# Narrower triangular inversions, squares summed before one matmul, and routers in column groups in a one-core encoder kernel

## The chip, the cores and the metric

One core of one Trainium2 chip runs the whole program. The metric is the device time of one execution in microseconds (us), taken as the median of several executions. One further execution was profiled; its trace gives every duration used below.

## What is computed

The program is a two-layer encoder trunk on 512 tokens with model width 1024, all in float32. The parts that matter here, cut from the reference:

```
def rms_norm(x, gain):
    return x * rsqrt(mean(x * x) + 1e-6) * gain
# layer 0: gated delta rule (4 heads) and RWKV-7 (8 heads) side by side; layer 1: HGRN2
m = a_low + eye(CHUNK)
sol = triangular_solve(m, rhs, lower=True, unit_diagonal=True)
# each layer: x += mixer(rms(x)); x += xattn(rms(x), rms(mem)); x += hmoe(rms(x))
group_logits = x @ w_group + b_group      # 4 groups
expert_logits = x @ w_expert + b_expert   # 16 experts
```

The delta rule and RWKV-7 each need the inverses of unit triangular matrices. The kernel works in chunks of 128 tokens, so one matrix is 128 x 128, and there are four chunks.

## The kernel before

Activations lie transposed: 8 tiles of 128 features x 512 tokens (`xT`, `hT`, `proj`). Large projections are split into high and low parts: `project_split_pe` runs three matmuls (L292 to L294) for each of 8 feature tiles and each half of a 256-column weight block, so 48 matmuls a block. VectorE (DVE) rounds a block to `w_hi` (L250), GpSimd (POOL) makes `w_lo` from it (L262), and the block's matmuls wait for that. The order on every engine is written out by hand; semaphores join the engines.

**Norms.** ScalarE (ACT) squares eight tiles into `work` (L170). `norm_pe` (L182) multiplies each by a matrix of ones and accumulates the eight products in one bank; ACT makes `rstd` of it (L176, L177). This is done for the input (norm 0), for the memory (256 tokens), and ahead of each cross attention. At the start the order on TensorE (PE) is: first projection block, norm 0, `rates_pe` (L567, eight matmuls with 8 stationary columns), second block.

**Routers.** Ahead of each MoE, `router_pe` takes the tokens as stationary operand: for each of 8 feature tiles four matmuls with 20 moving columns (L1972) and four with one column of ones for the squares (L1976). Two tiles are done after the second and the third output block and four after the last. Then ACT makes `rcol` (L2263, L2264), DVE does the routing in about 60 small steps from L1788 on, and PE meanwhile transposes the tokens (L1987). In layer 0 `v1_pe` (L1686) comes next on PE, then the rows picked by `L2034`.

**Inversions.** `inv_pe`, `inv_act`, `inv_dve` and `inv_pool` double the size of the inverted blocks in levels 1 to 6, for two groups g (four chunks each) at a time. One level is: X = C T (L376, four matmuls a group), from level 2 on the transposes of T (L384), a copy of X (L412) and of the transposed T (L418) by ACT, the product of the two (L395), and T minus it by DVE (L447). POOL masks the next C (L432). Up to level 5 T, X and their transposes have only two blocks of 64 x 64 on the diagonal that are not zero. Level 6 joins these blocks with 64 x 64 matmuls (L379, L398). There are two such rounds for the delta heads and four for the RWKV heads; in the latter, `slot_pe` of the heads before is put between the groups. A float32 matmul is two PE instructions in the trace, one of L292 to L294 or a transpose is one.

Of the kernel before, what the change touches and what calls it, by code (L numbers as in the profile page):

```python
# [17 lines left out]
ALU = mybir.AluOpType  # L18
ACT = mybir.ActivationFunctionType
AX = mybir.AxisListType  # L20
# [27 lines left out]
NCONST = C_EPS + 4  # L48
# [21 lines left out]
def build(nc, wst, moe13, moe2, par_d, con_d, x_d, mem_d, out_d, rows_d, mem1_d, v1_d):  # L70
    ctx = ExitStack()
    with ctx:
# [106 lines left out]
        def norm_pe(pe, k, n, tiles=range(DT)):  # L179
            for t in tiles:  # L180
                pe.wait_ge(S("norm_squared"), DT * k + t + 1)
                mm = nc.tensor.matmul(bank[7][:, 0:n], ones, work[:, t, 0:n], start=(t == 0), stop=(t == DT - 1))  # L182
            if t == DT - 1:
                mm.then_inc(S("norm_summed"), 1)
# [176 lines left out]

        def inv_pe(pe, r, bufs, between=None):

            for li in range(7):
                for g, (MT, Tt, TT, X, Cm) in enumerate(bufs):
# [8 lines left out]
                    for c in range(CH):  # L374
                        if li < 6:
                            mm = nc.tensor.matmul(bank[g][:, c * P:c * P + P], chunks(Cm)[:, c, :], chunks(Tt)[:, c, :],  # L376
                                                  start=True, stop=True)
                        else:
                            mm = nc.tensor.matmul(chunks(bank[g])[LOWER, c, UPPER], chunks(Cm)[UPPER, c, LOWER],  # L379
                                                  chunks(Tt)[UPPER, c, UPPER], start=True, stop=True)  # L380
                    mm.then_inc(S(f"inv_x_ready{g}"), 1)
                    if li > 1:
                        for c in range(CH):
                            mm = nc.tensor.transpose(bank[4 + g][:, c * P:c * P + P], chunks(Tt)[:, c, :], ident)  # L384
                        mm.then_inc(S(f"inv_turned{g}"), 1)
                if between and li:
                    between(2 * li - 2)
                for g, (MT, Tt, TT, X, Cm) in enumerate(bufs):
# [4 lines left out]
                    for c in range(CH):  # L393
                        if li < 6:
                            mm = nc.tensor.matmul(bank[2 + g][:, c * P:c * P + P], chunks(TT)[:, c, :], chunks(X)[:, c, :],  # L395
                                                  start=True, stop=True)
                        else:
                            mm = nc.tensor.matmul(chunks(bank[2 + g])[UPPER, c, LOWER], chunks(X)[LOWER, c, UPPER],  # L398
# [5 lines left out]
        def inv_act(act, r, bufs, between=None):  # L404
            for g, (MT, Tt, TT, X, Cm) in enumerate(bufs):
                act.wait_ge(S(f"inv_turned{g}"), 6 * r + 1)
                nc.scalar.activation(Tt, bank[2 + g][:, :], ACT.Copy).then_inc(S(f"inv_t{g}"), 1)
            for li in range(1, 7):
                for g, (MT, Tt, TT, X, Cm) in enumerate(bufs):
                    act.wait_ge(S(f"inv_x_ready{g}"), 6 * r + li)  # L410
                    if li < 6:
                        nc.scalar.activation(X, bank[g][:, :], ACT.Copy).then_inc(S(f"inv_x{g}"), 1)  # L412
                    else:
                        nc.scalar.activation(chunks(X)[LOWER, :, UPPER], chunks(bank[g])[LOWER, :, UPPER],
                                             ACT.Copy).then_inc(S(f"inv_x{g}"), 1)
# [23 lines left out]
        def inv_dve(dve, r, bufs, between=None):  # L439
            for li in range(1, 7):  # L440
                if between:
                    between(2 * li - 2)
                for g, (MT, Tt, TT, X, Cm) in enumerate(bufs):
                    dve.wait_ge(S(f"inv_tct_ready{g}"), 6 * r + li)
                    if li < 6:
                        dve.wait_ge(S(f"inv_t{g}"), 6 * r + li)
                        nc.vector.tensor_tensor(Tt, Tt, bank[2 + g][:, :], ALU.subtract).then_inc(S(f"inv_t{g}"), 1)  # L447
                    else:
                        dve.wait_ge(S(f"inv_tt{g}"), 7 * r + li)
                        top = chunks(TT)[UPPER, :, LOWER]  # L450
                        nc.vector.tensor_tensor(top, top, chunks(bank[2 + g])[UPPER, :, LOWER],
# [70 lines left out]
        def delta_prep_act(act, step):  # L522

            act.wait_ge(S("a_db"), 3)
# [32 lines left out]
        def rates_dve(dve):  # L557

            gain = gains("mix", 0).unsqueeze(2).broadcast_to([P, DT, 8])
            nc.vector.tensor_tensor(wdb, par[:, PC["wdb"]:PC["wdb"] + 64].rearrange("p (k n) -> p k n", k=DT), gain,  # L560
                                    ALU.mult).then_inc(S("a_db"), 1)
# [868 lines left out]
        def hgrn_pool(pool):  # L1430

            pool.wait_ge(S("tile_free1"), 2 + B_KV1)
            nc.gpsimd.memset(X_keys, 0.0).then_inc(S("zero_set"), 1)
            pool.wait_ge(S("zero_set"), 1)
# [178 lines left out]
        def xattn_pe(pe, L):  # L1613
# [38 lines left out]
            queries(0)  # L1652
# [95 lines left out]
        first_rows = con[:, C_ROW:C_ROW + 2 * P]  # L1748
        rcol, lnc = small[:, 952:956], small[:, 956:960]
# [26 lines left out]
        def gained_dve(dve, L):  # L1776

            for t in range(DT):
                b, half = first_xa[L] + 12 + t // 2, t % 2
                drain(dve, b, 1, [half], lambda h, i, n, bk: nc.vector.tensor_tensor(xT[:, t, :], xT[:, t, :], bk[:, :], ALU.add))  # L1780
# [3 lines left out]
        def moe_dve(dve, step, L):  # L1784
            bge = par[:, PC["bge"] + 20 * L:PC["bge"] + 20 * L + 20]
            dve.wait_ge(S("m_logits"), 2 * L + 1)
            dve.wait_ge(S("norm_rstd"), N_FFN[L] + 1)
            step(nc.vector.tensor_tensor(lg, bank[4][:, 0:80].rearrange("p (t n) -> p t n", n=20), bc3(rcol, 20), ALU.mult))  # L1788
# [23 lines left out]
            dve.wait_ge(S("m_exp"), L + 1)  # L1812
# [6 lines left out]
            dve.wait_ge(S("m_logits"), 2 * L + 2)  # L1819
# [146 lines left out]
        def router_pe(pe, L, tiles):  # L1966

            wge = par[:, PC["wge"] + 160 * L:PC["wge"] + 160 * L + 160].rearrange("p (k n) -> p k n", k=DT)
            for k in tiles:
                pe.wait_ge(S("norm_done"), DT * WHOLE[N_FFN[L]] + k + 1)  # L1970
                for t in range(CH):
                    lg_mm = nc.tensor.matmul(bank[4][:, 20 * t:20 * t + 20], chunks(hF[:, k, :])[:, t, :], wge[:, k, :],  # L1972
                                             start=(k == 0 and t == 0), stop=(k == DT - 1), skip_group_check=True)
                pe.wait_ge(S("norm_squared"), DT * N_FFN[L] + k + 1)
                for t in range(CH):
                    mm = nc.tensor.matmul(bank[7][:, t:t + 1], chunks(work[:, k, :])[:, t, :], ones[:, 0:1],  # L1976
                                          start=(k == 0 and t == 0), stop=(k == DT - 1), skip_group_check=True)
# [512 lines left out]
```

## Time and profile before

| | |
|---|---|
| median of 3 executions | 1894.85 us (1885.63 to 1896.58) |
| the profiled execution | 1891.77 us, its span 1889.8 us |
| TensorE busy | 1718.2 us (91% of the span) |
| VectorE, ScalarE, GpSimd busy | 890.4, 504.8, 477.8 us |
| mean granted clock of TensorE | 0.948 of full speed |

The span is the time from the first to the last instruction of the core; 1.97 us of the profiled execution lie outside it. A share of the span says how long an engine was at work, not that the end of the program waited for it. The granted clock is a fraction of 2.4 GHz.

### The profile page before, as it was taken

How to read it: one execution, taken by the hardware profiler on the slowest of the kernel's cores; microseconds unless marked ns; L12 is line 12 of the kernel's file. 1: busy time of each engine (PE TensorE's matmuls, PEld its weight loads, DVE VectorE, ACT ScalarE, POOL GpSimd, SP SyncE). 2: the span in 40 equal slices, each digit the busy share in tenths (PEclk: the TensorE clock that was granted, in tenths of full speed). 3: DMA queues.
4: the chain of work that ended last, by engine and by line, in shares of the span. 5: the costliest groups of instructions: out<-in, count | busy, mean ns of one | idle time of the engine just before them, and what ended most of it. 6: DMA issues, size and time to landing. Idle time of an engine off the chain costs nothing.

```text
span 1889.8 us, 21738 instructions
## 1 busy us (share of the span) xinstructions
PE 1718.2 (91%) x8260; PEld 1288.6 (68%) x8260; DVE 890.4 (47%) x1391; ACT 504.8 (27%) x876; POOL 477.8 (25%) x291
## 2 busy tenths in 40 slices
PE   7999987689987999999999699989987999799994
PEld 4778776388875878787444478868884777654443
DVE  2878674654455313522222242779993353312223
ACT  4242234544332200310000220535442122100002
POOL 1434341044313003101000123437562222100001
PEclk9999888799999999979999799999998999799997
DMA  5222800000002342234999523221112221359984
GB/s 210 73 84 89 282 8 1 0 1 2 1 1 89 112 140 83 89 134 175 370 361 368 226 89 111 89 89 45 46 46 89 89 89 45 154 212 364 365 325 156
DMA packets 42977, 250.62 MB, mean 133 GB/s; under 512 B 3984, under 2 KB 8080, under 8 KB 25232
## 3 DMA queue, kind: packets, MB, share of 16 engines
q1 hardware_dynamic: 30448, 202.84, 29.2%
q0 software_dynamic: 7696, 29.36, 4.4%
q10 hardware_dynamic: 4752, 17.30, 2.2%
q8 instruction: 55, 0.90, 0.2%
q14 instruction: 26, 0.21, 0.0%
HBM read 206.50 MB, written 41.42 MB: 131 GB/s over the span
## 4 chain that ended last, share of the span: by engine, by line
PE 77%; DVE 12%; ACT 4%; issue 4%; DMA 1%; POOL 1%; DVEq 0%; ACTq 0%; SPq 0%; POOLq 0%
PE banks L2009 12%; PE banks L292 10%; PE banks L294 10%; PE banks L293 10%; PE banks L2019 6%; PE banks L376 3%; PE banks L395 2%; PE banks L223 2%; PE banks L2034 2%; PE banks L220 1%; PE banks L384 1%; PE banks L2026 1%; PE banks L182 1%; PE banks L1480 1%; PE banks L1626 1%
## 5 line engine op out<-in xcount | busy, mean ns | idle before, releaser
L262 POOL TENSOR_TENSOR w_lo<-ring,w_hi 128x2048 fp32r<-128x2048 f32 x49 | 230.9, 4713 | 579.8 <-DVE w_hi L250 541.1
L292 PE MATMUL banks<-x_hi,w_hi 128*128 128x512 f32 x864 | 349.1, 404 | 19.7 <-DVE x_lo L277 15.3
L294 PE MATMUL banks<-x_hi,w_lo 128*128 128x512 f32 x864 | 341.0, 395 | 0.0
L293 PE MATMUL banks<-x_lo,w_hi 128*128 128x512 f32 x816 | 322.2, 395 | 0.0
L2009 PE MATMUL banks<-ring,proj 128*128 128x512 f32 x512 | 226.4, 595 | 0.0
L292 PEld LDWEIGHTS banks<-x_hi,w_hi 128*128 128x128 f32 x864 | 165.3, 191 | 60.9 <-DVE w_lo L240 16.6
L294 PEld LDWEIGHTS banks<-x_hi,w_lo 128*128 128x128 f32 x864 | 164.8, 191 | 35.2
L293 PEld LDWEIGHTS banks<-x_lo,w_hi 128*128 128x128 f32 x816 | 156.2, 191 | 34.8 <-issue 2.4
L2009 PEld LDWEIGHTS banks<-ring,proj 128*128 128x128 f32 x512 | 94.9, 190 | 109.3 <-issue 107.1
L345 DVE TENSOR_TENSOR proj<-banks,rstd 128x512 f32<-128x512 f32 (+1 forms) x78 | 53.4, 688 | 189.8 <-PE banks L294 166.5
L2110 POOL DMA_INDIRECT proj<-sorted_rows,smalli x16 | 15.5, 971 | 403.3 <-ACTq L1948 399.0
L2019 PE MATMUL banks<-ring,work 128*128 128x512 f32 x256 | 115.1, 592 | 0.0
L2019 PEld LDWEIGHTS banks<-ring,work 128*128 128x128 f32 x256 | 47.4, 190 | 53.6 <-issue 53.6
L1882 DVE TENSOR_TENSOR work<-work,banks 128x256 f32<-128x256 f32 x32 | 13.5, 421 | 148.4 <-ACT work L1934 148.4
L1934 ACT ACTIVATE work<-banks 128x256 f32<-128x256 f32 x32 | 12.3, 383 | 262.1 <-PE banks L2009 262.1
L432 POOL TENSOR_TENSOR ring<-ring,con 128x512 f32<-128x512 f32 x28 | 35.8, 1278 | 168.0 <-ACT ring L910 114.1
L1480 PE MATMUL banks<-work,ring 128*128 128x128 f32 x448 | 61.9, 284 | 15.3 <-DVE work L1296 9.2
L1480 PEld LDWEIGHTS banks<-work,ring 128*128 128x128 f32 x448 | 58.3, 197 | 23.5 <-issue 19.2
L250 DVE CAST w_hi<-ring 128x2048 fp32r<-128x2048 f32 x52 | 63.4, 1219 | 7.8 <-DMA ring<-in_wst 7.7
L432 POOL TENSOR_TENSOR hT<-hT,con 128x512 f32<-128x512 f32 x35 | 51.1, 1465 | 62.7 <-DVE hT L610 42.1
L170 ACT ACTIVATE work<-xT 128x512 f32<-128x512 f32 x40 | 23.6, 625 | 128.6 <-DVE xT L1780 94.2
L1890 DVE COPY proj<-banks 128x512 f32<-128x512 f32 x32 | 22.1, 691 | 64.6 <-PE banks L2019 64.6
(430 smaller groups left out, 2900.6 us busy)
## 6 DMA issues: line engine op xcount, KB each, us to landing
ring<-in_wst SPq DMA_DIRECT2D x69, 1024.0 KB, 4.9
ring<-in_moe SPq DMA_DIRECT2D x32, 2048.0 KB, 9.5
ring<-in_moe SPq DMA_DIRECT2D x32, 1024.0 KB, 11.6
sorted_rows<-proj ACTq DMA_DIRECT2D x32, 512.0 KB, 9.3
proj<-sorted_rows SPq DMA_DIRECT2D x28, 512.0 KB, 4.4
sorted_rows<-con POOLq DMA_DIRECT2D x1, 12288.0 KB, 54.7
xT<-in_x SPq DMA_DIRECT2D x4, 512.0 KB, 8.6
proj<-in_wst SPq DMA_DIRECT2D x2, 1024.0 KB, 7.9
```

The costliest lines, as they stand in the source:

```text
L223: mm = nc.tensor.matmul(bk[:, 0:n], w[:, k, h * P:h * P + P], src[:, k, 0:n], start=(k == 0), stop=(k == DT - 1))
L250: nc.vector.tensor_copy(w_hi[side(b)][:, :], ring[:, b % RING, :]).then_inc(S("w_high"), 1)
L262: nc.gpsimd.tensor_tensor(w_lo[side(b)][:, :], ring[:, b % RING, :], w_hi[side(b)][:, :], ALU.subtract).then_inc(S("w_split"), 1)
L292: nc.tensor.matmul(bk[:, :], wh[:, t, sl], x_hi[:, t, :], start=(t == 0), stop=False)
L293: nc.tensor.matmul(bk[:, :], wh[:, t, sl], low[:, t, :], start=False, stop=False)
L294: mm = nc.tensor.matmul(bk[:, :], wl[:, t, sl], x_hi[:, t, :], start=False, stop=(t == DT - 1))
L345: return nc.vector.tensor_tensor(tile_at(proj, base, i, b, h, first), bk[:, :], rstd, ALU.mult)
L376: mm = nc.tensor.matmul(bank[g][:, c * P:c * P + P], chunks(Cm)[:, c, :], chunks(Tt)[:, c, :], start=True, stop=True)
L432: nc.gpsimd.tensor_tensor(chunks(Cm), chunks(MT), over4(lvl[li]), ALU.mult).then_inc(S(f"inv_c{g}"), 1)
L1480: mm = nc.tensor.matmul(sbk[u % 3][:, c * P:c * P + P], chunks(k)[:, c, :], chunks(q)[:, c, :], start=True, stop=True)
L2009: mm = nc.tensor.matmul(bank[2 + u][:, :], xgT[u][:, k, :], w13[u][:, k, :], start=(k == 0), stop=(k == DT - 1))
L2019: mm = nc.tensor.matmul(ybank[u][half][:, :], hidT[u][:, a, :], w2e[u][:, a, half * T:half * T + T], start=(a == 0), stop=(a == 1))
```

## The change

- The moving operands T and X of levels 1 to 5 are stored as 64 columns a chunk (the upper block over the lower one), and so are the products. The transposes of T then have a stationary operand of 64 columns and give 64 partitions x 128 columns; ACT copies their two halves to the two diagonal blocks with two instructions in place of one.
- The eight tiles of squares are added up on DVE (seven adds) and one ones-matmul takes the sum. In layer 1 that matmul also moves behind the first query block (`fx + 8`), and DVE's adds stand ahead of its rounding of block `fx + 9`. At the start the rates move ahead of norm 0.
- Router: the 32 stationary columns are weights, the 512 tokens move; feature tile k writes to the 32 partitions of quarter k mod 4. The four partial sums are copied (`lgT`), transposed and added by one reduction on DVE. The rates are done likewise and folded by one matmul with a constant. The squares of the routers are added on DVE, tiles 0 to 6, and tile 7 is added by the matmul.
- GpSimd doesn't wait for its own fill of `X_keys`.

The diff, cut to its core:

```diff
-        def norm_pe(pe, k, n, tiles=range(DT)):
+        def add_squares_dve(dve, k, n, tiles):
             for t in tiles:
-                pe.wait_ge(S("norm_squared"), DT * k + t + 1)
-                mm = nc.tensor.matmul(bank[7][:, 0:n], ones, work[:, t, 0:n], start=(t == 0), stop=(t == DT - 1))
+                dve.wait_ge(S("norm_squared"), DT * k + t + 1)
+                if t > 1:
+                    dve.wait_ge(S("norm_added"), ADDS[k] + t - 1)
+                nc.vector.tensor_tensor(work[:, 0, 0:n], work[:, 0, 0:n], work[:, t, 0:n], ALU.add).then_inc(S("norm_added"), 1)
+        def norm_pe(pe, k, n):
+            pe.wait_ge(S("norm_added"), ADDS[k] + DT - 1)
+            nc.tensor.matmul(bank[7][:, 0:n], ones, work[:, 0, 0:n], start=True, stop=True).then_inc(S("norm_summed"), 1)
...
+        def blocks64(ap):
+            return ap[:, 0:CH * 64].rearrange("p (c n) -> p c n", n=64)
...
-                            mm = nc.tensor.matmul(bank[g][:, c * P:c * P + P], chunks(Cm)[:, c, :], chunks(Tt)[:, c, :],
+                            mm = nc.tensor.matmul(blocks64(bank[g])[:, c, :], chunks(Cm)[:, c, :], blocks64(Tt)[:, c, :],
                                                   start=True, stop=True)
...
-                            mm = nc.tensor.transpose(bank[4 + g][:, c * P:c * P + P], chunks(Tt)[:, c, :], ident)
+                            mm = nc.tensor.transpose(bank[4 + g][UPPER, c * P:c * P + P], blocks64(Tt)[:, c, :], ident)
...
-                            mm = nc.tensor.matmul(bank[2 + g][:, c * P:c * P + P], chunks(TT)[:, c, :], chunks(X)[:, c, :],
+                            mm = nc.tensor.matmul(blocks64(bank[2 + g])[:, c, :], chunks(TT)[:, c, :], blocks64(X)[:, c, :],
                                                   start=True, stop=True)
...
-                        nc.scalar.activation(X, bank[g][:, :], ACT.Copy).then_inc(S(f"inv_x{g}"), 1)
+                        nc.scalar.activation(blocks64(X), blocks64(bank[g]), ACT.Copy).then_inc(S(f"inv_x{g}"), 1)
...
-                        nc.scalar.activation(TT, bank[4 + g][:, :], ACT.Copy).then_inc(S(f"inv_tt{g}"), 1)
+                        for half in HALVES:
+                            ins = nc.scalar.activation(chunks(TT)[half, :, half], chunks(bank[4 + g])[UPPER, :, half], ACT.Copy)
+                        ins.then_inc(S(f"inv_tt{g}"), 1)
...
-                        nc.vector.tensor_tensor(Tt, Tt, bank[2 + g][:, :], ALU.subtract).then_inc(S(f"inv_t{g}"), 1)
+                        nc.vector.tensor_tensor(blocks64(Tt), blocks64(Tt), blocks64(bank[2 + g]),
+                                                ALU.subtract).then_inc(S(f"inv_t{g}"), 1)
...
             for k in range(DT):
-                mm = nc.tensor.matmul(bank[6][0:8, :], wdb[:, k, :], xT[:, k, :], start=(k == 0), stop=(k == DT - 1))
+                quarter = slice(32 * (k % 4), 32 * (k % 4) + 32)
+                mm = nc.tensor.matmul(bank[6][quarter, :], small[:, 888 + 8 * k:920 + 8 * k], xT[:, k, :], start=(k < 4), stop=(k >= 4))
             mm.then_inc(S("a_db"), 1)
+        def rates_fold_pe(pe):
+            pe.wait_ge(S("a_db"), 3)
+            nc.tensor.matmul(bank[6][0:8, :], con[:, C_FOLD:C_FOLD + 8], W[9], start=True, stop=True).then_inc(S("a_db"), 1)
...
             for k in tiles:
+                quarter = slice(32 * (k % 4), 32 * (k % 4) + 32)
                 pe.wait_ge(S("norm_done"), DT * WHOLE[N_FFN[L]] + k + 1)
-                for t in range(CH):
-                    lg_mm = nc.tensor.matmul(bank[4][:, 20 * t:20 * t + 20], chunks(hF[:, k, :])[:, t, :], wge[:, k, :],
...
+                mm = nc.tensor.matmul(bank[4][quarter, :], par[:, base + 20 * k:base + 20 * k + 32], hF[:, k, :],
+                                      start=(k < 4), stop=(k >= 4))
+            if k < DT - 1:
+                return
+            mm.then_inc(S("m_logits"), 1)
+            pe.wait_ge(S("norm_added"), ADDS[N_FFN[L]] + DT - 2)
+            for i, sq in enumerate((work[:, 0, :], work[:, DT - 1, :])):
+                if i:
+                    pe.wait_ge(S("norm_squared"), DT * N_FFN[L] + DT)
...
+            mm.then_inc(S("norm_summed"), 1)
+            pe.wait_ge(S("m_exp"), 2 * L + 1)
+            for t in range(CH):
+                mm = nc.tensor.transpose(bank[5][:, t * P:t * P + P], lgT[:, t * P:t * P + P], ident)
+            mm.then_inc(S("m_logits"), 1)
...
             project_split_pe(pe, B_IN, 1, 0)
+            rates_pe(pe)
             pe.wait_ge(S("con_in"), 16)
             norm_pe(pe, 0, T)
-            rates_pe(pe)
+            rates_fold_pe(pe)
...
-                        if b > 0:
-                            norm_pe(pe, N_XAT[1], T, [2 * b - 2, 2 * b - 1])
-                    norm_pe(pe, N_XAT[1], T, [DT - 2, DT - 1])
                     pe.wait_ge(S("mem_in"), 144)
+                    project_split_pe(pe, fx + 8, 1, K_XQ[1])
+                    norm_pe(pe, N_XAT[1], T)
...
-                    if b > 0:
-                        router_pe(pe, L, [2 * b - 2, 2 * b - 1])
-                router_pe(pe, L, [DT - 2, DT - 1])
+                    if b == 2:
+                        router_pe(pe, L, range(4))
+                router_pe(pe, L, range(4, DT))
...
                     split_stream_dve(dve, K_XQ[1], gains("xat", 1))
+                    add_squares_dve(dve, N_XAT[1], T, range(1, DT))
                 high_part(dve, 0, fx+9)
```

On ACT, `lgT` is copied after the eight squares and ahead of `rcol`, and the partial rates (`W[9]`) after the squares of norm 0 and ahead of `rstd`. In `gained_dve` the add of tile t - 1 stands ahead of the drain of tile t, from t = 2 on.

## Rows read from the trace of the kernel before

**Rows 1.** The page: shares of the span by engine in the chain that ended last.

```profile
PE 77%; DVE 12%; ACT 4%; issue 4%; DMA 1%; POOL 1%; DVEq 0%; ACTq 0%; SPq 0%; POOLq 0%
```

**Rows 2.** Timeline of the start: start us, us, engine, line, operation, count.

```profile
18.01 4.60 POOL L262 TENSOR_TENSOR w_lo<-ring,w_hi 128x2048 fp32r<-128x2048 f32 x1 [17.57 <-DVE w_hi L250]
...
26.01 7.03 PE L182 MATMUL banks<-work,con 128*128 128x512 f32 x16
32.97 7.03 PE L567 MATMUL banks<-xT,small 128*8 128x512 f32 x16
```

**Rows 3.** Timeline of TensorE where two column halves are written in turn.

```profile
572.27 0.32 PE L970 MATMUL banks<-work,proj 128*64 128x128 f32 x1
572.28 0.32 PE L970 MATMUL banks<-proj 128*64 128x128 f32 x1
```

**Rows 4.** The chain that ended last, layer 1's attention norm: start us, us, what.

```profile
1489.99 3.43 PE banks L182 x8
```

**Rows 5.** The same chain at the end of layer 1's last block and in its router.

```profile
1621.61 0.23 PE banks L294
1621.83 0.80 PE banks L1972 x8
1622.63 0.88 PE banks L1976 x8
1632.26 0.25 DVE small L1788
```

**Rows 6.** Windows of 9 and 4 us: busy time and granted clock (PEclk).

```profile
834.00:843.00 9.00, 9.00 (x44) 9.00 (x44) 0.00 (x0) 0.00 (x0) 0.00 (x0) 0.50 1.01 429
324.00:328.00 4.00, 1.39 (x10) 1.20 (x11) 3.07 (x7) 3.65 (x5) 0.00 (x0) 1.00 0.02 4
```

**Rows 7.** Timeline of TensorE in one inversion level with nothing put between.

```profile
386.62 1.06 PE L376 MATMUL banks<-hT 128*128 128x128 f32 x8
387.52 0.60 PE L384 MATMUL banks<-con,hT 128*128 128x128 f32 x4
387.95 1.06 PE L395 MATMUL banks<-ring 128*128 128x128 f32 x8
388.95 1.13 PE L395 MATMUL banks<-hT,ring 128*128 128x128 f32 x8
```

**Rows 8.** Timeline of TensorE: 64 moving columns, and changes of shape.

```profile
430.51 0.56 PE L951 MATMUL banks<-proj,work 128*128 128x64 f32 x4
430.91 0.33 PE L376 MATMUL banks<-ring 128*128 128x128 f32 x1
404.76 0.66 PE L384 MATMUL banks<-con,ring 128*128 128x128 f32 x4
405.35 0.32 PE L379 MATMUL banks<-hT 64*64 64x64 f32 x2
```

**Rows 9.** Timeline: a VectorE operation under a GpSimd one.

```profile
576.51 4.70 POOL L262 TENSOR_TENSOR w_lo<-ring,w_hi 128x2048 fp32r<-128x2048 f32 x1 [38.74 <-ACT w_hi L246]
576.78 4.98 DVE L1026 SCALAR_TENSOR_TENSOR proj<-proj,par 128x512 f32<-128x512 f32 x1
```

**Rows 10.** Timeline of layer 1 ahead of its second query block.

```profile
1492.10 5.39 DVE L277 SCALAR_TENSOR_TENSOR x_lo<-xT,par,x_hi 128x512 fp32r<-128x512 f32 x8 [1.38 <-ACT x_hi L271]
1497.41 1.22 DVE L250 CAST w_hi<-ring 128x2048 fp32r<-128x2048 f32 x1
1498.70 4.61 POOL L262 TENSOR_TENSOR w_lo<-ring,w_hi 128x2048 fp32r<-128x2048 f32 x1 [27.45 <-DVE w_hi L250]
```

**Rows 11.** Groups of instructions by line and shape: count, busy us, mean ns, idle before.

```profile
L447 DVE TENSOR_TENSOR hT<-hT,banks 128x512 f32<-128x512 f32 x30 | 20.2, 685 | 7.9 <-PE banks L395 7.6
L451 DVE TENSOR_TENSOR ring<-ring,banks 64x256 f32<-64x256 f32 x12 | 4.9, 412 | 5.0 <-PE banks L398 4.8
L418 ACT ACTIVATE ring<-banks 128x512 f32<-128x512 f32 x60 | 35.6, 593 | 2.4 <-PE banks L384 2.4
```

**Rows 12.** Timeline of the first delta round: a level's first matmuls behind VectorE.

```profile
236.65 1.13 PE L376 MATMUL banks<-hT 128*128 128x128 f32 x8 [0.79 <-DVE hT L447]
```

More of the change, by code:

```diff
@@ L406, in inv_act @@
                 act.wait_ge(S(f"inv_turned{g}"), 6 * r + 1)
-                nc.scalar.activation(Tt, bank[2 + g][:, :], ACT.Copy).then_inc(S(f"inv_t{g}"), 1)
+                for half in HALVES:
+                    ins = nc.scalar.activation(blocks64(Tt)[half, :, :], chunks(bank[2 + g])[half, :, half], ACT.Copy)
+                ins.then_inc(S(f"inv_t{g}"), 1)
             for li in range(1, 7):
@@ L417, in inv_act @@
                         act.wait_ge(S(f"inv_turned{g}"), 6 * r + li)
-                        nc.scalar.activation(TT, bank[4 + g][:, :], ACT.Copy).then_inc(S(f"inv_tt{g}"), 1)
+                        for half in HALVES:
+                            ins = nc.scalar.activation(chunks(TT)[half, :, half], chunks(bank[4 + g])[UPPER, :, half], ACT.Copy)
+                        ins.then_inc(S(f"inv_tt{g}"), 1)
                 if between:
@@ L559, in rates_dve @@
             gain = gains("mix", 0).unsqueeze(2).broadcast_to([P, DT, 8])
+            nc.vector.memset(small[:, 952:976], 0.0)
             nc.vector.tensor_tensor(wdb, par[:, PC["wdb"]:PC["wdb"] + 64].rearrange("p (k n) -> p k n", k=DT), gain,
@@ L1650, in out @@
                 mm.then_inc(S("x_out"), 1)
-            queries(0)
+            if L == 0:
+                queries(0)
             queries(1)
@@ L1748, in build @@
         first_rows = con[:, C_ROW:C_ROW + 2 * P]
+        lgT = W[12]
         rcol, lnc = small[:, 952:956], small[:, 956:960]
@@ L2227, in _ @@
             split_stream_act(act, 0, gains("mix", 0), lambda t: act.wait_ge(S(f"x_in{t // 2}"), 16))
-            norm_act(act, step, 0, xT, T)
+            square_act(act, 0, xT, T)
+            act.wait_ge(S("a_db"), 2)
+            nc.scalar.activation(W[9], bank[6][:, :], ACT.Copy).then_inc(S("a_db"), 1)
+            rstd_act(act, step, 0, T)
             mixer0_act(act, step)
@@ L2261, in _ @@
                 square_act(act, N_FFN[L], xT, T, lambda t: act.wait_ge(S(f"tile_free{t % 2}"), 2 + fx + 12 + t // 2 + 1))
+                act.wait_ge(S("m_logits"), 3 * L + 1)
+                nc.scalar.activation(lgT, bank[4][:, :], ACT.Copy).then_inc(S("m_exp"), 1)
                 act.wait_ge(S("norm_summed"), N_FFN[L] + 1)
@@ L2325, in _ @@
             high_part(dve, 0, B_IN + 1)
+            add_squares_dve(dve, 0, T, range(1, DT))
             dve.wait_ge(S("con_in"), 16)
             drain_scaled(dve, 0, B_IN, 1, 0)
-            dve.wait_ge(S("a_db"), 2)
+            dve.wait_ge(S("a_db"), 4)
             nc.vector.tensor_tensor(t8, bank[6][0:8, :], rstd[0:8, :], ALU.mult).then_inc(S("a_db"), 1)
@@ L2339, in _ @@
                 if L == 0:
+                    add_squares_dve(dve, N_MEM, M, range(1, DT))
                     drain_residual(dve, B_AOUT, 2, 0)
@@ L2349, in _ @@
                     drain_copies("dve", dve, fx, 4, 1, proj, 0, M)
+                    add_squares_dve(dve, N_XAT[0], T, range(1, DT))
                     drain_copies("dve", dve, fx + 4, 2, 1, proj, 8, 256)
```

45 lines of the change are left out of this document (22 added, 23 removed).

## The prediction

> **What bounds the kernel now.** I read the page's chain first: three quarters of the time that led to the end is TensorE's [rows 1], and it is spread over projections, inversions, norms and routers, so a matmul taken away is worth its time where nothing else is late behind it. Then I read each place that the edit touches: the timeline of the start, the chain through norms and routers, one inversion level, and the clock in windows. The reader is to see three kinds of place. At the start and in the middle of the projections TensorE never rests, and norms and rates lie on the path in full [rows 2, 4]. Behind the last output block the router's small matmuls fill TensorE, and VectorE's routing starts only when the last of them is through ACT [rows 5]. In an inversion level of the RWKV heads the matmul groups follow each other without a gap [rows 7]; in the delta rounds TensorE waits up to 0.8 us a level for VectorE's subtraction [rows 12].
>
> **Terms, against the profiled 1891.77 us** (span 1889.8 and 1.97 around it; it is 3.1 us below the median of the runs).
>
> **1. Start.** Eight 512-column float32 matmuls take from 26.01 to 32.97, the eight of the rates until 40.0 [rows 2], 0.435 us an instruction, 14.0 us in all. The new norm is one matmul, 0.87 us. The rates have four column groups. Two column halves show matmuls that start 0.01 us apart [rows 3], so groups run side by side. I take four side by side: 16 instructions in four sets, 1.74 us. After them stand ACT's copy of 0.59 us [rows 11], under which the norm's matmul runs, and the fold of 0.87 us; with 0.5 us of hand-overs the stretch takes 3.7 us. VectorE's seven adds have two inputs in SBUF. Such an operation, started under a GpSimd one, ends 0.55 us after it [rows 9], so the adds may wait for GpSimd's split of the second block, which starts at 18.0 [rows 2] when VectorE's rounding ends. 18.0 + 4.6 + 7 x 0.72 = 27.6 us (0.69 an add, the size of [rows 11], and its semaphore) is still before the matmul that wants them. Saved: 10.3 us. Bounds: 5.1 us if the groups don't overlap, 10.9 us if no hand-over shows.
>
> **2. Memory norm and first attention norm.** Seven of eight matmuls go: 7 x 0.87 = 6.1 us for 512 columns and 3.0 us for 256. VectorE's adds of the memory norm stand ahead of a drain. They delay it by up to 5 us and GpSimd's next split with it, but that split isn't due until two blocks of 10.9 us later (48 instructions of 0.227, from [rows 5]). The adds of the first attention norm stand among drains of blocks that keep TensorE alone busy. I cost the adds at nothing; without that cover the memory norm would give its 3 us back. Saved: 9.1 us.
>
> **3. Second attention norm.** The row of the last eight instructions [rows 4] ends at 1493.42; the query block then runs for 10.9 us to 1504.3. GpSimd has the next block's low part at 1503.3, just in time [rows 10]. In the new order the 3.43 us of matmuls between the output blocks are gone, so all shifts to 1486.6 as the end of the last output block. The query block must wait for the first low tile, 1492.10 + 0.67 - 3.43 = 1489.3, and ends at 1500.2; norm at 1501.1. Now the next wait: VectorE ends the low tiles at 1494.1, its seven adds at 1499.1, the rounding (1.22) at 1500.4, and GpSimd (4.61) at 1505.0. Queued behind these adds are that rounding, GpSimd's split and the second query block, which starts at 1505.0 where it started at 1504.3. So the 6 us of matmuls buy nothing here; the place costs 0.7 us. TensorE rests nearly 4 us before it and may come back at 1.2 GHz, which I put at 1.3 us more. Bounds: +0.5 and +4. Taken: +2.0.
>
> **4. Routers.** Between output blocks a pair of tiles took twice 0.80 + 0.88 = 3.4 us [rows 5], two pairs a layer, 6.8 us, behind which the next block waits. The new visit is one set of four groups, eight instructions side by side in two steps of 0.435, 0.87 us plus 0.2 for the changes of shape: 5.7 us saved a layer. Behind the last block 10.4 us pass from 1621.83 until L1788 [rows 5]. The new tail: the last residual, its gain and the hand-over 1.4; the matmul of the last tile 0.87 (tiles 4 to 6 run before it); 16 one-column instructions at 0.11, 1.8, beside which ACT copies `lgT`; ACT's two small steps, beside four transposes of 0.11, 0.7; the reduction on VectorE 0.6. That is 5.4, so 5.0 us saved in layer 1. In layer 0 the clock stood at half for 9 us of this stretch [rows 6]; I take 1 us more there: 6.0 us. In both layers VectorE's 60 steps come next and shift whole, as the picked rows do. Sum: 2 x 5.7 + 5.0 + 6.0 = 22.4 us. Bounds: 15 (no overlap and the same clock fall) and 26.
>
> **5. Inversions.** Eight instructions with 128 moving columns take 0.90 (L376) and 1.00 us (L395), four transposes 0.43 [rows 7]. Four instructions with 64 moving columns take 0.40, that is 0.10 each [rows 8]: half the columns save a tenth to a fifth, because something other than columns sets the pace. Two groups save (0.90 + 1.00 - 1.60) x 2 = 0.60 us a level. Against it, from level 2 on, the transposes have another shape than the matmuls around them. After the 64 x 64 matmuls of level 6 the transposes take 0.59 us where they take 0.43 elsewhere [rows 7, 8], so a change of shape costs up to 0.16 us (nothing, where that gap has another reason); four a level, I take 0.11 each, 0.45. The transposes with 64 stationary columns are not in the trace: bounds half (0.22) and twice (0.87) of 0.43 for each group; I take 0.43, the row nearest to them. Net -0.15 to -0.2 for levels 2 to 5 of four RWKV rounds, 16 x 0.2 = 3.2, and level 1, partly at half clock, 4 x 0.35 = 1.4. The copies on ACT are two instead of one for the transposed T, but at half the size, and the copy of X halves; ACT's four copies of 0.59 [rows 11] fill half a level, so that is hidden; were it not, it would cost some 0.2 us a level. In the delta rounds TensorE waits for VectorE, and the first subtraction shrinks from 0.685 to about 0.41 us [rows 11, 12]: 10 x 0.27 = 2.7. Saved: 7. Bounds: 24 saved, 17 lost.
>
> Here the Trainium skill speaks against the change. In "TensorEngine Tiling (Array Packing)", Key Properties, it says that changing the tiling mode drains TensorE. By that rule, the trace agrees: the 0.16 us above would be the drain. Under Restrictions it adds that column tiling excludes the transpose mode for float32. No row of this trace shows whether that holds here; the first rival prices the mechanism.
>
> Together: -10.3 - 9.1 + 2.0 - 22.4 - 7.0 = -46.8, so 1891.8 - 46.8 = 1845 us. The dropped GpSimd wait is worth nothing: TensorE waits for other things there.
>
> **Rivals.** (a) The narrow transposes become ordinary float32 matmuls, two instructions for one. For: a float32 product is two instructions everywhere, and no row shows a column-group transpose. Against: nothing but that. Each level gains 2 x 0.43 of work: 16 x 0.87 and four times the last level give 17.4 us, the delta rounds some 5 of it more where their wait doesn't hide it: 1845 + 23 = 1868 us. The Trainium skill's page "TensorEngine Tiling (Array Packing)", Restrictions, would have it so.
> (b) The column groups don't run side by side when there are four. For: only two are seen [rows 3]. Against: the same rows, with starts 0.01 us apart. Then the rates cost 5.2 us more and the routers 2 x (2.6 + 1.3): 1845 + 13 = 1858 us.
> (c) Slower than before: the granted clock falls to 1.2 GHz in the inversions with their narrower matmuls, as it did in the routers with matmuls of 1 and 20 columns [rows 6]. A level of 4.66 us then takes some 8.7: +4 us in 20 RWKV levels, 80 us, 1925 us. It decides from the point where about 12 of the 20 levels are at half clock; with fewer the other terms win. Against it: from 324 to 328 TensorE had only 10 instructions and kept 2.4 GHz [rows 6].
> (d) Changes of shape are free and the narrow transposes take half: 17 us more saved, 1828 us.
>
> **Chances.** Forecast 0.50, (a) 0.22, (b) 0.13, (c) 0.06, (d) 0.09. This kernel's runs differ by 0.6%, so 1% is about what a measurement tells. Faster by over 1% (below 1876) are the forecast, (b), (d) and most of (a): 0.91; within 1% the rest of (a) with half of the unlucky sums, 0.04; slower 0.05 from (c). The range holds the forecast with its bounds, (b), (d) and (a): 1826 to 1870 us.
>
> **What would show it.** The second block's first matmul at about 29.7 us in place of 40. The 16 rate instructions in four steps. One L182-like matmul a norm. TensorE idle for about 4 us ahead of the second query block of layer 1, ended by GpSimd's low part. L1788's successor about 5.4 us behind the last output block. Matmuls of the inversions 0.10 us apart; narrow transposes one instruction each and 0.11 us apart, with a gap at each change of shape, and a level of about 4.5 us in the first RWKV round. It would be wrong if the transposes double, if the clock row falls below 0.9 in the RWKV rounds, or if the adds wait for GpSimd in a place where TensorE waits for them.

## Result and profile after

The changed kernel's median is 1891.07 us in 14 runs (1860.3 to 1906.7), the kernel before's 1889.45 us beside them (1885.6 to 1896.6). By the medians nothing was gained, where 1845 us, 46.8 less than the profiled 1891.8, was forecast; the median lies above the range of 1826 to 1870 us. A ratio of 0.990 [0.986, 0.993] comes out when executions more than 1.5% above the fastest of their kernel are set aside as slow, which are seven of the changed kernel's fourteen and none of before's, and so part of the effect itself. The times of before spread over 11 us, those of after over 46, and they follow the mean granted clock of TensorE: 0.939 at 1860.3 us, 0.925 at 1884.2, 0.914 at 1906.7; before's profiled execution has 0.948. The profiled execution took 1863.22 us, 28.6 less than before's.

First the clock row of the page: 40 slices of the span, the granted clock in tenths of full speed; of after, and of a second profile of the same kernel (r1 below).

```profile
PEclk9999988679888999999999899999998999899997
```

```profile
PEclk9999767778888999999999899998998999899997
```

Slices 6 to 12 are the delta rounds and the RWKV heads, where the inversions are. The chain that ended last has TensorE on 75% of its way, before 77% [rows 1]; "issue" grew from 4 to 6.

```profile
PE 75%; DVE 12%; issue 6%; ACT 4%; POOL 2%; DMA 1%; DVEq 0%; ACTq 0%; SPq 0%; POOLq 0%
```

**Start.** Timeline of TensorE: start us, us, engine, line, what, count. It answers to [rows 2].

```profile
25.77 1.92 PE L589 MATMUL banks<-xT,small 128*32 128x512 f32 x16
27.71 1.10 PE L193 MATMUL banks<-work,con 128*128 128x512 f32 x2
28.74 1.02 PE L595 MATMUL banks<-work,con 128*8 128x512 f32 x2
29.69 0.50 PE L301 MATMUL banks<-x_hi,w_hi 128*128 128x512 f32 x1
```

Sixteen rate instructions pass in 1.92 us, four side by side, and the second block starts at 29.7 us in place of 39.9.

**Router, layer 1.** Timelines of TensorE and VectorE, which answer to [rows 5].

```profile
1598.28 1.06 PE L2003 MATMUL banks<-proj,par 128*32 128x512 f32 x6
1599.65 1.04 PE L2003 MATMUL banks<-proj,par 128*32 128x512 f32 x2 [0.31 <-DVE proj L1812]
1600.62 1.95 PE L2013 MATMUL banks<-con,work 128*128 128x1 f32 x16
1602.43 0.64 PE L2018 MATMUL banks<-con,work 128*128 128x128 f32 x4
```

```profile
1603.10 0.49 DVE L1817 TENSOR_REDUCE small<-banks 128x80 f32<-128x320 f32 x1 [3.51 <-PE banks L2018]
1603.63 0.24 DVE L1819 TENSOR_TENSOR small<-small 128x80 f32<-128x80 f32 x1
```

From the end of the last block to L1819 (L1788 before) are 5.35 us; 5.4 were forecast, 10.4 it was.

**One inversion level, at half and at full clock.** Timeline of TensorE, the second halves of two stretches of the first RWKV round; the lower one answers to [rows 7].

```profile
365.88 1.92 PE L391 MATMUL banks<-ring 128*128 128x64 f32 x8
367.59 1.06 PE L399 MATMUL banks<-con,ring 128*64 128x128 f32 x4
368.44 1.81 PE L391 MATMUL banks<-hT 128*128 128x64 f32 x8
...
374.20 1.06 PE L391 MATMUL banks<-ring 128*128 128x64 f32 x4
...
381.23 1.06 PE L391 MATMUL banks<-ring 128*128 128x64 f32 x8
382.12 0.60 PE L399 MATMUL banks<-con,ring 128*64 128x128 f32 x4
382.56 1.00 PE L391 MATMUL banks<-hT 128*128 128x64 f32 x8
383.40 0.60 PE L399 MATMUL banks<-con,hT 128*64 128x128 f32 x4
383.84 1.00 PE L410 MATMUL banks<-ring 128*128 128x64 f32 x8
384.95 1.07 PE L410 MATMUL banks<-hT,ring 128*128 128x64 f32 x8
385.86 1.06 PE L391 MATMUL banks<-ring 128*128 128x64 f32 x8
```

A level takes 8.32 us (365.88 to 374.20) at half clock and 4.63 (381.23 to 385.86) at full; before it took 4.7. Starts are 0.10 to 0.11 us apart for 64 columns as for 128: half the columns save almost nothing. The narrow transposes (L399) come in fours, one instruction each.

**The first RWKV round by windows**: busy time of each engine (count), granted clock, DMA share, GB/s. After, then before from the same place on.

```profile
359.00:363.00 4.00, 4.00 (x21) 4.00 (x19) 1.38 (x2) 1.43 (x5) 2.25 (x3) 0.50 0.00 0
...
371.00:375.00 4.00, 4.00 (x21) 4.00 (x21) 0.98 (x3) 0.75 (x2) 0.67 (x1) 0.50 0.00 0
375.00:378.00 3.00, 3.00 (x17) 2.89 (x16) 0.63 (x2) 1.14 (x3) 1.27 (x1) 0.50 0.00 0
378.00:381.00 3.00, 2.89 (x21) 2.68 (x21) 0.42 (x1) 1.14 (x3) 1.26 (x1) 0.80 0.01 3
...
384.00:390.00 6.00, 5.79 (x53) 5.57 (x52) 1.86 (x4) 3.02 (x8) 3.52 (x3) 1.00 0.00 0
```

```profile
379.90:383.30 3.40, 3.40 (x19) 3.40 (x18) 1.41 (x3) 1.19 (x2) 2.11 (x2) 0.50 0.00 0
383.30:387.00 3.70, 3.70 (x33) 3.62 (x33) 2.06 (x3) 2.98 (x8) 1.79 (x2) 1.00 0.00 0
```

This is where the time went. Both kernels enter the round at 1.2 GHz, after a lull in TensorE's work. Before left it after 3.4 us, after only after some 20, although TensorE had no gap in either.

In the third round the clock of before stays at full, and that of after falls 1.3 us behind its first 64-column matmul and stays down for some 14 us. Windows from there on, after, then before from the same place:

```profile
457.60:471.40 13.80, 13.80 (x69) 13.03 (x70) 2.23 (x6) 4.82 (x14) 4.99 (x4) 0.51 0.00 1
```

```profile
465.80:479.60 13.80, 13.52 (x123) 13.12 (x123) 6.22 (x13) 7.47 (x16) 7.37 (x6) 1.00 0.00 1
```

TensorE had rested 1.80 and 1.30 us shortly ahead of both.

**Where the lead came and went.** The same instruction in both profiles (first after, lead in us): second block -10.2; first RWKV transposes 346.8, -20.7; the same of rounds 2 to 4 -13.4, -8.2, -2.5; the end of the RWKV rounds 586.5, +4.7; first key block behind the memory norm +2.1; first scores of layer 0 718.7, -4.6; first expert of layer 0 859.6, -18.8; output blocks of layer 1 -17.5; first scores of layer 1 1499.2, -15.9; first expert of layer 1 1639.3, -28.3; end -28.6. So the terms are: start -10.2, delta stretch (from the second block to the first RWKV transposes) -10.5, RWKV rounds +25.4, norms -2.6, -6.7 and +1.6, routers -14.2 and -12.5, the rest +1.1.

### The profile page after: what moved, and what is told of

Same layout as the page of the kernel before. It is cut to its first block, busy times and chain, and to the rows that moved or that the text cites. A ratio compares the mean times of both kernels' runs of the same rounds, so it can differ in the third digit from the quotient of the medians.

```text
span 1861.2 us, 21413 instructions
## 1 busy us (share of the span) xinstructions
PE 1682.7 (90%) x8022; PEld 1260.2 (68%) x8022; DVE 921.9 (50%) x1434; ACT 509.9 (27%) x951; POOL 479.5 (26%) x291
## 4 chain that ended last, share of the span: by engine, by line
PE 75%; DVE 12%; issue 6%; ACT 4%; POOL 2%; DMA 1%; DVEq 0%; ACTq 0%; SPq 0%; POOLq 0%
PE banks L2048 12%; PE banks L301 9%; PE banks L303 9%; PE banks L302 9%; PE banks L2058 6%; PE banks L391 3%; PE banks L410 3%; PE banks L232 2%; PE banks L2073 2%; PE banks L399 2%; PE banks L229 1%; PE banks L2065 1%; PE banks L1506 1%; PE banks L1652 1%; PE banks L1674 1%
## 5 line engine op out<-in xcount | busy, mean ns | idle before, releaser
L301 PEld LDWEIGHTS banks<-x_hi,w_hi 128*128 128x128 f32 x864 | 164.4, 190 | 66.5 <-DVE w_lo L249 16.7
L1506 PEld LDWEIGHTS banks<-work,ring 128*128 128x128 f32 x448 | 58.6, 198 | 23.2 <-issue 18.8
```

Source lines behind the costliest of these rows:

```text
L301: nc.tensor.matmul(bk[:, :], wh[:, t, sl], x_hi[:, t, :], start=(t == 0), stop=False)
L1506: mm = nc.tensor.matmul(sbk[u % 3][:, c * P:c * P + P], chunks(k)[:, c, :], chunks(q)[:, c, :], start=True, stop=True)
```

## Experiments

Theory A: 64-column matmuls leave TensorE at 1.2 GHz where it enters an inversion at that level; nothing else is wrong. Rivals: other edits cost the time (B), or the narrow transposes, the changes of shape and the second copies do (C). "Lead" is, as above, against the profile of before. All runs lie beside runs of before with medians of 1888.8 to 1892.0 us.

**e1: all inversions as before.**

```
 # inv_pe, inv_act, inv_dve of the kernel before; the rest of the change stays
```

> The changed kernel with the inversions of the kernel before (128 moving columns, whole transposes, one copy each); start, norms and routers stay changed. Theory A (the 64-column matmuls leave TensorE at 1.2 GHz in the RWKV inversions, which is all that went wrong): the profile's 1863.2 us gives back the 25.4 us that the RWKV stretch lost and the 9.2 us that the delta rounds gained, so about 1847 us, with runs no further apart than the 11 us of the kernel before and a mean granted clock of 0.945 or more. Theory B (the routers, rates and norms lower the clock or cost time elsewhere, and the inversions only show it): it stays at 1863 us or above with a clock of 0.94 or less.

Measured 1850.3 us (1842.7 to 1851.6), 0.979 [0.976, 0.982], clock 0.950. The lead is -7.2 at the first and at the fourth RWKV round and at their end: 0.0 us where the change lost 25.4. Then -10.1, -16.9, -32.3, -29.5, -43.5: norms and routers give what they should. B falls: all edits but the inversions give 39 us, 39.8 by the prediction's terms 1 to 4. That the two sums agree is partly luck: the routers gave 29.4 us where 22.4 had been forecast, and the delta stretch took 2.9 us more than in before.

**e1b: packed in the delta rounds only.**

```
+def inv_pe(pe, r, bufs, between=None):
+    (inv_pe_packed if r < 2 else inv_pe_full)(pe, r, bufs, between)
```

> As the run before it, but the two delta rounds keep the packed inversion; only the four RWKV rounds have the full one. Theory A: the delta rounds' 9.2 us stay gained, 1838 us. If the 9.2 us of the delta stretch came from something else than the packed inversion (the lerp behind it or the clock at the start), it equals the run with all inversions full, 1847 us.

Measured 1849.0 us (1842.6 to 1860.8), 0.979 [0.974, 0.984]: no 9 us. The first 64-column matmuls of the delta rounds here run at 1.2 GHz (clock 0.50 from 210 to 230 us), and first to last start are 74.2 us apart, 71.1 with full inversions (e1), 66.4 in the profile of after where the clock was full. So the delta rounds gain some 5 us or lose 3, by the clock on which they start. Behind the fourth RWKV round's start the lead slips by 4.3 us with full inversions too, with a granted clock of 0.83 from 500 to 520 us where e1 has 0.91.

**e2: the packed inversions alone, on the kernel before.**

```
-mm = nc.tensor.matmul(bank[g][:, c * P:c * P + P], chunks(Cm)[:, c, :], chunks(Tt)[:, c, :],
+mm = nc.tensor.matmul(blocks64(bank[g])[:, c, :], chunks(Cm)[:, c, :], blocks64(Tt)[:, c, :],
...
```

> The kernel before with the packed inversions alone. Theory A: 1891.8 - 9.2 + 25.4 = 1908 us in an execution like the profiled one of the changed kernel, up to 44 us more in others (the changed kernel's own spread), mean clock 0.94 or less. Theory B: at or below the kernel before, 1885 us (the 7 us of the prediction).

Measured 1913.0 us (1907.8 to 1916.1), 1.012 [1.010, 1.015], clock 0.930. The lead goes from -1.9 at the first RWKV round to +23.5 at their end: 25.4 us again. The edit alone makes the kernel slower.

**e3: each 64-column block streamed twice.** Everything else of the packing stays, so this parts A from C.

```
-mm = nc.tensor.matmul(blocks64(bank[g])[:, c, :], chunks(Cm)[:, c, :], blocks64(Tt)[:, c, :],
+mm = nc.tensor.matmul(wide(bank[g], c), chunks(Cm)[:, c, :], twice(Tt, c), start=True, stop=True)
 # twice: the 64 columns through a stride of 0 as 2 x 64; wide: columns 64c to 64c + 127
```

> The changed kernel with each 64-column block streamed twice in a 128-column matmul in levels 1 to 5 (the surplus 64 result columns are overwritten by the next block or never read); packed results, narrow transposes, and the smaller operations of VectorE and ScalarE stay. Theory A (the width of the moving operand sets whether the clock rises): RWKV at the pace of before, so 1863.2 - 25.4 = 1838 us, small spread, clock 0.945 or more, first RWKV round at full clock some 4 us after its first copies. Rival C (the narrow transposes, the changes of shape or the second copies keep TensorE at half clock or cost the time): no change, 1863 us or more.

Measured 1849.5 us (1846.6 to 1850.4), 0.979 [0.976, 0.981], clock 0.951. Timeline of its first RWKV round:

```profile
369.43 1.88 PE L399 MATMUL banks<-ring 128*128 128x128 f32 x8
371.10 1.91 PE L399 MATMUL banks<-hT 128*128 128x128 f32 x8
372.81 1.10 PE L420 MATMUL banks<-ring 128*128 128x128 f32 x8
373.74 1.06 PE L420 MATMUL banks<-hT,ring 128*128 128x128 f32 x8
...
375.52 0.60 PE L409 MATMUL banks<-con,ring 128*64 128x128 f32 x4
```

Two groups of eight at half pace, 1.7 us apart, then 0.9: full clock after 3.4 us, as before. With twice the streaming the kernel is some 40 us faster than the changed one. The narrow transposes (L409) and their copies are all still there, so C falls. From the first to the fourth RWKV round the lead stays at -10.4 to -10.9; behind the fourth round's start it slips by 2.7 to -8.1. The time is 11 us above the 1838 expected, because the lead that the profile of after had won in the delta stretch, 10.5 us, was only 0.5 here.

**e4 and e4b: twice in levels 1 and 2, or in level 1 alone.**

```
-if li < 6:          # twice
+if li < 3:          # e4;  e4b: li < 2
```

> The changed kernel with the 64-column blocks streamed twice in levels 1 and 2 only; levels 3 to 6 are the 64-column matmuls of the change. Theory A in its narrower form (matmuls of 64 columns leave the clock where it is: at 1.2 GHz they don't raise it, at 2.4 GHz they keep it, as from 381 to 390 us in the changed kernel's profile): the two levels raise the clock, the rest keeps it, so the RWKV stretch takes what it took before and the time equals the run with all levels streamed twice, 1849.5 us. Other form (64-column matmuls also let a full clock fall, or raise it only by chance): 1860 us or more, with 1.2 GHz seen again in levels 3 to 6.

> As the run before it, with level 1 alone streamed twice. Level 1 at 1.2 GHz is about as long as the 3.4 us that the kernel before needed to come to 2.4 GHz, so theory A gives anything from 1849.5 us (the clock has risen by the end of level 1 in all four rounds) to the changed kernel's 1863 to 1907 us (in none); taken: two or three of four rounds rise, 1855 us. The rival with narrow transposes or changes of shape gives no change, 1863 us or more.

Measured 1838.3 us (1833.3 to 1843.4), 0.973 [0.970, 0.975], and 1842.3 us (1834.7 to 1848.0), 0.973 [0.970, 0.977]. Windows of e4's first RWKV round, with level 3 from 366 on:

```profile
358.90:362.00 3.10, 3.10 (x17) 3.10 (x16) 1.31 (x2) 1.14 (x3) 1.68 (x2) 0.52 0.00 0
362.00:366.00 4.00, 4.00 (x38) 4.00 (x38) 1.54 (x3) 3.06 (x9) 2.42 (x3) 1.00 0.00 0
366.00:370.00 4.00, 3.95 (x36) 3.79 (x36) 1.51 (x4) 1.66 (x5) 1.92 (x3) 1.00 0.00 0
...
378.00:382.00 4.00, 3.90 (x37) 3.79 (x36) 1.44 (x3) 2.27 (x6) 2.53 (x2) 1.00 0.00 0
```

The wide levels bring the clock up and the narrow ones keep it. The first three RWKV rounds gain 1.7 us against before (lead -20.9 to -22.6), the fourth gives 0.9 of it back; with level 1 alone the four lose 1.8. Both came out below what I had written, by 11 and 13 us: the delta stretch gave 10.6 and 7.4 us here where e3's gave 0.5, as in the profile of after. What sets the clock at the start of that stretch in one execution or another stays open. The delta rounds themselves can be compared over all profiles, from the first to the last start of their X = C T matmuls: 71.0 to 72.5 us in the four with full inversions (before, e1, e5, e6), 65.1 to 67.5 in the five whose first levels are streamed twice (e3, e4, e4b, e7, e8), and 66.3, 74.2, 74.3 and 90.1 in the four with 64 columns throughout (after, e1b, e2, r1). So with the first levels wide the packing gained some 4 to 7 us there in every profile.

**e5: five of the second attention norm's adds moved** (inversions as in e1).

```
+add_squares_dve(dve, N_XAT[1], T, range(1, 6))
 drain_residual(dve, B_COUT + 3, 1, 6)
 split_stream_dve(dve, K_XQ[1], gains("xat", 1))
-add_squares_dve(dve, N_XAT[1], T, range(1, DT))
+add_squares_dve(dve, N_XAT[1], T, range(6, DT))
```

> The changed kernel with full inversions (1850 us) and five of VectorE's seven adds of the second attention norm ahead of the last output block's residuals, where VectorE waits 4.7 us for TensorE; the other two stay. If the adds ahead of the rounding are what holds the second query block (term 3 of the prediction), the rounding and GpSimd's low part come 5 x 0.78 = 3.9 us earlier, and the block with them: 1846 us. If GpSimd or the arrival of the weights holds it, no change, 1850 us.

Measured 1843.9 us (1842.3 to 1845.8), 0.975 [0.973, 0.977], which looks like a hit and isn't. Between layer 1's output blocks and its first scores the lead changes by +0.3, in e1 by +1.4: 1.1 us came of 3.9; the rest of the 4.0 us between the two spans lies in other stretches. GpSimd had the low part at 1468.6, but TensorE was at the first query block until 1470.6, since that block ran at half clock at first.

**e6: the routers alone, on the kernel before.**

```
 # router_pe, moe_dve, gained_dve and their calls as changed; rates_pe, norm_pe and inversions as before
```

> The kernel before with the new routers alone (its first seven squares of the router's norm added on VectorE; start, other norms and inversions as before). By the landmarks of the run with full inversions the two routers gave 15.4 and 14.0 us where the prediction has 22.4 in all: 1889.2 - 29.4 = 1860 us. If part of that gain came from the other edits (a clock that stood higher when the stretch began), it is nearer to the prediction's 1867 us.

Measured 1861.9 us (1861.5 to 1862.4), 0.984 [0.982, 0.987]. The lead is -2.3 at the scores of layer 0 and -18.1 at its first expert (15.8 us), -16.7 and -29.5 in layer 1 (12.8 us).

**e7: e4 with e5's adds. e8: the norm's last two tiles on TensorE, in its rest.**

```
 # e8, beside e4 and the five early adds
+for i, t in enumerate((0, 6, 7)):      # work[0] holds the sum of the first six
+    mm = nc.tensor.matmul(bank[7][:, 0:n], ones, work[:, t, 0:n], start=(i == 0), stop=(i == 2))
 project_split_pe(pe, fx + 8, 1, K_XQ[1])
-norm_pe(pe, N_XAT[1], T)
```

> Levels 1 and 2 streamed twice (1838.3 us) together with five adds of the second attention norm ahead of the last residuals. The run with the adds alone showed that TensorE is the next to be late there: its first query block starts at 1.2 GHz after 3.0 us of rest and takes 13.9 us in place of 10.9, so of 3.9 us only 1.2 came through. The two edits lie far apart: 1838.3 - 1.2 = 1837 us.

> As the run before it, but the last two tiles of the second attention norm aren't added on VectorE: TensorE sums the added six, the seventh and the eighth in three steps of 0.87 us, inside the 3.0 us in which it rests ahead of the first query block. If the rest is what lets the clock fall there (the clock theory, in another place), the block takes 10.9 us again (-3.0), the norm's matmul no longer stands behind it (-0.9), and the low part is ready before it is wanted: 1837 - 3.5 = 1833.5 us. If the clock falls all the same, only the 0.9 us of the matmul come: 1836 us.

Measured 1834.8 us (1833.1 to 1837.7), 0.971 [0.969, 0.973], and 1833.2 us (1831.3 to 1836.2), 0.971 [0.969, 0.973]: the medians don't part them, the traces do. Timeline of TensorE in e7, and windows over its first query block:

```profile
1447.69 0.77 PE L301 MATMUL banks<-x_hi,w_hi 128*128 128x512 f32 x1 [3.00 <-DVE x_lo L286]
1448.26 0.63 PE L302 MATMUL banks<-x_lo,w_hi 128*128 128x512 f32 x1
```

```profile
1447.70:1454.10 6.40, 6.40 (x16) 5.05 (x17) 6.30 (x10) 3.28 (x6) 0.00 (x0) 0.54 0.00 0
1454.10:1461.40 7.30, 7.30 (x33) 6.03 (x33) 0.62 (x1) 0.00 (x0) 4.60 (x1) 1.00 0.13 22
```

The same of e8:

```profile
1443.39 2.73 PE L200 MATMUL banks<-work,con 128*128 128x512 f32 x6
1446.55 0.47 PE L309 MATMUL banks<-x_hi,w_hi 128*128 128x512 f32 x1 [0.43 <-DVE x_lo L294]
1446.86 0.39 PE L310 MATMUL banks<-x_lo,w_hi 128*128 128x512 f32 x1
```

```profile
1446.50:1450.50 4.00, 3.95 (x17) 3.30 (x18) 4.00 (x7) 3.97 (x8) 0.00 (x0) 1.00 0.00 0
```

After 3.0 us of rest the block starts at half clock and takes 13.7 us; after 0.43 us it starts at full clock and takes 10.9. From layer 1's output blocks to its first scores the lead changes by -3.2 us, in e7 by +0.5, a step of 3.7 where 3.9 had been expected, with one profile of each. Here work put into the rest was worth more than the same work saved. e8 has the lowest median of the study, 55.7 us below the median of before's runs beside it.

**r1: the changed kernel again.**

> The changed kernel once more, for a second profile and its spread beside the other two. Median 1891 us, single times from 1860 to 1907 us as before. If the profile falls on a long execution, the clock theory expects the added time in the inversions: 1.2 GHz also through the first levels of the delta rounds (their 64-column matmuls from the first to the last start over 72 us in place of 66.4) and longer in the RWKV rounds. A rival (the time comes from somewhere else, such as transfers of weights) expects the landmarks outside the inversions to drift apart instead.

Measured 1886.7 us (1863.5 to 1906.3), 0.990 [0.987, 0.993]; the profile fell on a span of 1887.1 us, clock 0.923. Here is the 64-column line of the inversions in the delta rounds (count, ns min/median/max, first and last start), first of after's profile, then of r1:

```profile
L391 PE MATMUL banks<-hT x160: 222/275/323, 206.1 to 272.5; 128*128 128x64 f32 x160
```

```profile
L391 PE MATMUL banks<-hT x160: 223/421/477, 207.6 to 297.8; 128*128 128x64 f32 x160
```

66.4 us became 90.2, with a median of 421 ns in place of 275; the RWKV rounds lost the same 25.4 us (lead +5.0 to +30.4). Of the 25.9 us between the two profiles 25.7 lie ahead of the first RWKV round. So what parts these two executions is the clock in the delta rounds, and the changed kernel's median is near the longer of them. That the same holds for its longest executions, up to 1907 us, isn't shown: none of them was profiled, only their lower granted clock is known.

## Why the prediction was wrong

The step that failed is term 5, the inversions, put at -7 us with -4.6 for the RWKV rounds. They measured +25.4 in three profiles out of three with the packed form throughout; the delta rounds, put at -2.7, measured from -5 to +19 (66.4 and 90.2 us where full inversions took 71.1 in e1), by the clock they ran on. Point by point:

**1. Start.** -10.3 forecast, -10.2 measured, with all four groups side by side (1.92 us for 1.74). Rival (b) is false.

**2. Memory norm and first attention norm.** -3.0 and -6.1 forecast; -2.6 and -6.7 measured, -3.0 and -6.8 in e1. The adds cost nothing where they were said to be hidden.

**3. Second attention norm.** +2.0 forecast, +1.6 measured, of other parts. I let the first query block run 10.9 us and TensorE rest nearly 4 before the second. But the block itself starts after the 3.00 us of rest that the removed matmuls had filled (1472.46, first low tile), runs at half clock for 6 us and takes 13.7; so the rest behind it is 0.96 us, ended by GpSimd as forecast. The right sum was luck, and it hid that in this profile the fall of the clock is the main price, and so what to mend: e5, made by my account, got 1.1 of 3.9 us; e8, made by the clock's, got its 3.7. In r1, the same kernel, the place costs +3.7 us: behind the rest of 3.00 us the clock is at half for 3.4 us only, but TensorE then rests 2.09 us ahead of the second query block, and the clock is at half for 3.4 us more. Timeline of r1, where the second block starts:

```profile
1512.85 0.50 PE L301 MATMUL banks<-x_hi,w_hi 128*128 128x512 f32 x1 [2.09 <-POOL w_lo L271]
```

So the price of the place changes from one execution to the next, and in both the clock is part of it.

**4. Routers.** -22.4 forecast, -26.7 measured in after and -28.7 in e6. The tail was right, 5.35 us for 5.4. What was left out is the clock behind the visits between blocks. Windows of before in layer 0 and layer 1:

```profile
800.00:805.00 5.00, 5.00 (x33) 4.56 (x33) 1.72 (x3) 0.63 (x1) 3.60 (x1) 0.81 0.01 3
805.00:810.00 5.00, 5.00 (x20) 4.00 (x20) 0.00 (x0) 0.00 (x0) 1.11 (x1) 0.85 0.61 190
...
820.00:825.00 5.00, 5.00 (x17) 3.95 (x16) 0.00 (x0) 0.00 (x0) 0.00 (x0) 0.66 0.00 0
...
1595.00:1605.00 10.00, 10.00 (x39) 8.06 (x38) 1.17 (x2) 0.64 (x1) 2.89 (x1) 0.83 0.57 210
```

Each dip is a loss of time at full clock of its share: 5 x 0.19 + 5 x 0.15 = 1.7 us, 5 x 0.34 = 1.7, 10 x 0.17 = 1.7. A visit of 3.6 us of 20-column and 1-column matmuls was followed by 3.4 us of block at half clock in three cases of four; after's windows there show 1.00. Layer 0: 5.7 + 2 x 1.7 + a tail of 12.1 - 5.35 = 6.8 gives 15.9, measured 15.8 in e6 and 14.2 in after. Layer 1: 5.7 + 1.7 + 5.1 = 12.5, measured 12.8 in e6 and 12.5 in after. So the term closes against this profile of before; how often the clock falls behind a visit changes from one execution to the next. In e2, whose routers are those of before, it fell behind two visits of four, and the layer 0 stretch was 3.4 us shorter than in before's profile. The trace had all this: I read the clock at the tail [rows 6] and not behind the visits.

**5. Inversions.** The pace of a 64-column instruction was right (0.10 us), and a level at full clock takes 4.63 us where 4.5 were forecast; what it gains over before is 0.1 us. Wrong was the clock. I took level 1 to be partly at half clock, as before, and the rest at full. Rival (c) had the mechanism at a chance of 0.06, and I argued against it with a stretch in which a sparse TensorE kept 2.4 GHz [rows 6]. That row is about keeping a full clock, which the narrow matmuls do as well; the question was coming up from 1.2. Rival (c) had the clock fall and 80 us. In the first round it falls at the same place as in before and then fails to rise, for some 17 us longer; the four rounds lose 7.3, 5.2, 5.7 and 7.2 us. In the third round it does fall where before's stays at full, in all three profiles with 64 columns throughout. Whether the narrow matmuls help it to fall there isn't shown, since it fell in e1b too, which has full inversions in that round; but there it was back after 3.4 us, and in the three after some 14.

Rival (a) is false. Line L399 has 240 transposes with 64 stationary columns, one instruction each, median 273 ns, in starts of 0.11 us: as the full ones. The Trainium skill, "TensorEngine Tiling (Array Packing)", Restrictions, has column tiling exclude the transpose mode for float32; by the trace these narrow ones cost no more than full ones, and the measurement decides. What a change of shape costs can't be told apart in these rows: eight matmuls take 0.84 us with a change on either side (382.56 to 383.40), and with one 0.89 (381.23 to 382.12) or 1.11 (383.84 to 384.95). Rival (d) is false too: it wanted 17 us more over 20 levels, and at full clock a packed level saves 0.1 us. Where the clock doesn't spoil it, as in the delta rounds of the five kernels whose first levels are wide, the packing gains 4 to 7 us against the 2.7 of the term.

## What to carry to other kernels

Before a matmul is made narrower, look at the granted clock at the point where its stage begins: a narrow form that costs nothing at 2.4 GHz can hold a stage that starts at 1.2 GHz there, and feeding the first one or two levels wider than needed (e4) gave here both the full clock and the smaller operations of the narrow form. Price each rest of TensorE with what follows it at half clock, and fill it with work that it must do anyway rather than move that work behind it. A median that moves little while the spread grows fourfold can mean an effect that depends on the clock at which a stage begins; two profiles of the same kernel showed where it lay here.

## What was not expected of the hardware

- TensorE worked without a gap for 20 us (359.0 to 379.2 us of after) on float32 matmuls of 64 moving columns and narrow transposes and stayed at 1.2 GHz; with the same blocks streamed twice it came to 2.4 GHz after 3.4 us. Behind two wide levels the narrow ones kept 2.4 GHz for the rest of each RWKV round (e4).
- Eight float32 instructions with 64 moving columns take 0.84 to 0.91 us from start to start, with 128 columns 0.89 (e3, 374.63 to 375.52 us); only groups without a rest in them are counted. At half clock it is 1.60 to 1.71 us against 1.67 to 1.71: whatever sets this pace scales with the clock, the columns don't set it.
- A rest of 3.0 us ahead of a block cost 2.8 us in the block (13.7 against 10.9) in after and e7, with some 6 us at half clock, and was followed by only 3.4 us at half clock in r1; a rest of 0.43 us (e8) cost nothing.
- Four column groups of 32 run side by side: 16 instructions of 512 columns in 1.92 us, where 16 over one group took 7.03.
